# Weight units between the transposes of the normed X, and a head with X in parts and the SiLU later

## The edit

1. X is loaded by three transfers with a semaphore each (row tile 0; two halves of row tile 1), and ACT squares each part when it is there. GpSimd issues the load of the constants after X has landed, not first.
2. The SiLU of the condition moves on ACT from before the squares to behind the split of the first layer's operand, and DVE waits for it, and for the constants, only before the first `modulation`.
3. In the first block PE transposes three quarters of Xn, runs unit 0, transposes the fourth, and goes on with unit 1. In the second block it transposes two quarters, runs unit 0 and transposes the other two. The transposes use PSUM banks 4 to 7 and 2 to 5, the row products of group 0 use banks 0 and 1.
4. ACT and DVE split the units 1 and 2 of the group earlier between the parts of the operand, and DVE norms the last one (or two) of the blocks later. ACT's loop over the two layers is unrolled.
5. In the second block GpSimd issues the first 12 pieces of `w_ada` before it clears `cmp_in[0]`, not after.

```diff
@@ -94,6 +94,8 @@
...
 PLACE = (3, 2, 0, 1)
+T_BANKS = (4, 5, 6, 7, 2, 3, 4, 5)
+WQ_BANKS = (4, 5, 6, 7, 0, 1, 2, 3)
 TM_END = B_KR + 64 - (TM_G - 1) * 512
@@ -422,8 +425,11 @@
...
             sp.dma_start(ring[:, 0, :], stream[0]).then_inc(w_ready[0], 16)
-            sp.dma_start(SM[:, :], small).then_inc(loaded, 16)
-            sp.dma_start(X[:, :, :], x.rearrange("b (t p) d -> p (b t) d", p=P)).then_inc(loaded, 16)
+            sp.dma_start(SM[:, :], small).then_inc(small_ready, 16)
+            sp.dma_start(X[:, 0, :], x[0, 0:P, :]).then_inc(x_load[0], 16)
+            for half in range(2):
+                cols = slice(half * (DM // 2), (half + 1) * (DM // 2))
+                sp.dma_start(X[:, 1, cols], x[0, P:2 * P, cols]).then_inc(x_load[1 + half], 16)
             sp.dma_start(crow, cond.rearrange("p (a b) -> p a b", a=2)).then_inc(cond_ready, 16)
@@ -474,10 +480,13 @@
...
-            def rows_group(g, n, pair, cols=512, use=None, layer=None, after_first=None, place=(0, 1, 2, 3)):
+            def rows_group(g, n, pair, cols=512, use=None, layer=None, after_first=None, place=(0, 1, 2, 3), rest=()):
...
                 for s in range(R):
+                    if s == 1:
+                        for norm, part in rest:
+                            transposed(norm, part)
                     if use is not None:
@@ -524,15 +533,27 @@
...
                         for t in range(T):
-                            last = pe.transpose(ps[:, (b + first) % 8, kk * SEQ + t * P:kk * SEQ + (t + 1) * P],
+                            last = pe.transpose(ps[:, banks[b], kk * SEQ + t * P:kk * SEQ + (t + 1) * P],
                                                 Xn[:, t, k * P:(k + 1) * P], ident)
...
-            pe.wait_ge(loaded, 32)
+            def transposed(i, part):
+
+                pe.wait_ge(xn_done, i * 8 + 2 * (part + 1))
+                for b in (2 * part, 2 * part + 1):
+                    for kk in range(2):
+                        k = 2 * b + kk
+                        for t in range(T):
+                            last = pe.transpose(ps[:, T_BANKS[b], kk * SEQ + t * P:kk * SEQ + (t + 1) * P],
+                                                Xn[:, t, k * P:(k + 1) * P], ident)
+                    last.then_inc(ht_full, 1)
+
+            pe.wait_ge(small_ready, 16)
             with pe.Fori(0, LAYERS) as l:
-                prenorm(l)
+                for part in range(3):
+                    transposed(l, part)
                 for i in range(TM_G - 2):
-                    rows_group(l * LAYER_G + i, l * TM_N + i, i % 2, layer=None if i else l)
+                    rows_group(l * LAYER_G + i, l * TM_N + i, i % 2, layer=None if i else l, rest=() if i else ((l, 3),))
                 for p, cols in ((0, 512), (1, TM_END)):
@@ -660,9 +681,10 @@
...
-            prenorm(LAYERS)
+            transposed(LAYERS, 0)
+            transposed(LAYERS, 1)
             for i in range(TM2_G):
-                rows_group(G_TM2 + i, N_TM2 + i, i % 2, use=None if i else LAYERS)
+                rows_group(G_TM2 + i, N_TM2 + i, i % 2, use=None if i else LAYERS, rest=() if i else ((LAYERS, 2), (LAYERS, 3)))
             pe.wait_ge(c2_ready, 16)
@@ -965,23 +987,30 @@
...
-                act.wait_ge(x_done, T * i + 1)
+                if i == 0:
+                    act.wait_ge(x_load[0], 16)
+                else:
+                    act.wait_ge(x_done, T * i + 1)
                 f(Xn[:, 0, :], X[:, 0, :], ACT.Square, accum_out=ss2[:, 0:1]).then_inc(sq_done, 1)
                 for half in range(2):
-                    act.wait_ge(x_half if half == 0 else x_done, i + 1 if half == 0 else T * i + 2)
+                    if i == 0:
+                        act.wait_ge(x_load[1 + half], 16)
+                    else:
+                        act.wait_ge(x_half if half == 0 else x_done, i + 1 if half == 0 else T * i + 2)
                     cols = slice(half * (DM // 2), (half + 1) * (DM // 2))
...
-            def prenorm(i, use, scale, shift, first=0, weights=None):
+            def prenorm(i, use, scale, shift, banks, weights=None):
                 for part in range(4):
-                    if weights is not None and part == 3:
+                    if weights is not None and part == 2:
                         next_high(weights, 0)
+                        next_high(weights, 1)
                     b = 2 * part + 1
...
                         k = 2 * b + kk
-                        f(hT[:, k, :], ps[:, (b + first) % 8, kk * SEQ:(kk + 1) * SEQ], ACT.Identity, scale=scale(k),
+                        f(hT[:, k, :], ps[:, banks[b], kk * SEQ:(kk + 1) * SEQ], ACT.Identity, scale=scale(k),
                           bias=shift(k)).then_inc(ht_act, 1)
@@ -1035,21 +1064,24 @@
...
             high(0, 0, True).then_inc(hi_done, 1)
-            act.wait_ge(loaded, 32)
-            act.wait_ge(cond_ready, 16)
-            f(crow, crow, ACT.Silu).then_inc(c_ready, 1)
-            with act.Fori(0, LAYERS) as l:
+            for l in range(LAYERS):
                 square_sums(l)
+                if l:
+                    next_high(l * LAYER_G, 0, True)
                 for b in range(8):
-
+                    if b == 2 and l == 0:
+                        next_high(l * LAYER_G, 0, True)
+                    if b == 6:
+                        next_high(l * LAYER_G, 1)
                     act.wait_ge(ht_full, l * 8 + (b + 1))
-                    if b == 4:
-                        next_high(l * LAYER_G, 0, True)
                     for k in (2 * b, 2 * b + 1):
-                        ins = f(hh[:, k, :], ps[:, b, (k % 2) * SEQ:(k % 2 + 1) * SEQ], ACT.Copy, scale=gcol[:, k:k + 1])
+                        ins = f(hh[:, k, :], ps[:, T_BANKS[b], (k % 2) * SEQ:(k % 2 + 1) * SEQ], ACT.Copy, scale=gcol[:, k:k + 1])
                     ins.then_inc(nh_done, 1)
-                for c in range(1, R):
+                if l == 0:
+                    act.wait_ge(cond_ready, 16)
+                    f(crow, crow, ACT.Silu).then_inc(c_ready, 1)
+                for c in range(2, R):
                     next_high(l * LAYER_G, c)
@@ -1139,8 +1171,8 @@
...
             act.wait_ge(gsc_done, 1)
-            prenorm(LAYERS, LAYERS, lambda k: gsc[:, 0, k:k + 1], lambda k: mod[:, k:k + 1], weights=G_TM2)
-            for c in range(1, R):
+            prenorm(LAYERS, LAYERS, lambda k: gsc[:, 0, k:k + 1], lambda k: mod[:, k:k + 1], T_BANKS, weights=G_TM2)
+            for c in range(2, R):
                 next_high(G_TM2, c)
@@ -1442,8 +1474,10 @@
...
+            pool.wait_ge(small_ready, 16)
+            for j in range(3):
+                pool.wait_ge(x_load[j], 16)
             pool.dma_start(area(C1, CONST1_W), const1).then_inc(c1_ready, 16)
-            pool.wait_ge(loaded, 32)
             with pool.Fori(0, LAYERS) as l:
@@ -1476,8 +1510,9 @@
...
             rstd_of(LAYERS, sq_done, prs_done)
+            modulation(A_TM2 // 2, ADA_TM2)
             pl.memset(cmp_in[0], 0.0).then_inc(zeroed, 1)
-            modulation(A_TM2 // 2, ADA_TM2 + ADA_FM2)
+            modulation((A_TM2 + ADA_TM2) // 2, ADA_FM2)
             modulation(A_NSA // 2, 2)
@@ -1526,34 +1561,38 @@
...
-            def normed(i):
+            def normed(block):
+
+                cols = slice(block * 512, (block + 1) * 512)
+                for t in range(T):
+                    ts(Xn[:, t, cols], X[:, t, cols], rstd2[:, t:t + 1], None, ALU.mult).then_inc(xn_done, 1)
+
+            def prenorm(i, use, scale, shift, banks, weights=None):
                 dve.wait_ge(prs_done, i + 1)
-                for block in range(4):
-                    cols = slice(block * 512, (block + 1) * 512)
-                    for t in range(T):
-                        ts(Xn[:, t, cols], X[:, t, cols], rstd2[:, t:t + 1], None, ALU.mult).then_inc(xn_done, 1)
-
-            def prenorm(i, use, scale, shift, first=0, weights=None):
-
-                normed(i)
+                for block in range(4 if weights is None else 2):
+                    normed(block)
...
                         k = 2 * b + kk
-                        o, src = hT[:, k, :], ps[:, (b + first) % 8, kk * SEQ:(kk + 1) * SEQ]
+                        o, src = hT[:, k, :], ps[:, banks[b], kk * SEQ:(kk + 1) * SEQ]
                         ts(o, src, scale(k), shift(k), ALU.mult, ALU.add).then_inc(ht_dve, 1)
...
                 for part in range(4):
-                    if part < 3:
+                    if part < 3 and not (weights is not None and part == 1):
                         shifted(part + 1)
-                    if weights is not None and part == 3:
+                    low_part(parts[part], use, part)
+                    if weights is not None and part < 2:
+                        normed(2 + part)
+                    if weights is not None and part == 1:
                         next_low(weights, 0)
-                    low_part(parts[part], use, part)
+                        shifted(2)
```

(33 more changed lines are left out.)

## The computation

```python
def _layer(x, g_pre, ..., w_in, ...):            # first block, two layers
    h = _rms_norm(x, g_pre)
    proj = jnp.einsum('bsd,de->bse', h, w_in)     # S = 256 rows, D = 2048
    ...
    return x + _rms_norm(y, g_post)

def second_block(x, c, w_ada, b_ada, ...):
    c_act = jax.nn.silu(c)
    mod = (c_act @ w_ada[l] + b_ada[l]).reshape(B, 6, 1, D)
    shift1, scale1, gate1, shift2, scale2, gate2 = jnp.moveaxis(mod, 1, 0)
    h = rmsnorm(x, g_norm_mix[l]) * (1.0 + scale1) + shift1
    ... = split_cols(h @ w_in[l], IN_SIZES)
    ...
    x = x + gate1 * (... @ w_out[l])
    h2 = rmsnorm(x, g_norm_ffn[l]) * (1.0 + scale2) + shift2
    x = x + gate2 * peer_ffn(h2, ...)
```

## Baseline

| what | before |
|---|---|
| median of three runs | 3060.03 us |
| the profiled execution | 3059.6 us, span 3057.9 us |
| mean granted TensorE clock | 0.987 of full speed |
| PE busy | 2937.6 us (96%) |
| DVE busy | 2136.1 us (70%) |
| ACT busy | 1306.8 us (43%) |
| PE idle before the transposes of `prenorm` (L527), waiting for DVE | 77.3 us in 8 waits, of this 27.4 us at the start |
| first transpose / first product of a row projection, first layer | 27.41 us / 32.44 us |
| first transpose, second layer | 475.96 us |
| first transpose / first row product, second block | 925.04 us / 930.78 us |
| one unit of row products on PE | 24 products, 5.44 us |

### One profiled run, no edit

The page is one execution under the profiler, slowest core; times in us unless marked ns, Lnnn a source line. Parts: engine busy times, 40 slices in busy tenths (PEclk is TensorE's granted clock), DMA queues, the critical chain, the costliest instruction groups (busy, mean ns, idle before and its releaser), DMA issues.

```text
span 3057.9 us, 43944 instructions
## 1 busy us (share of the span) xinstructions
PE 2937.6 (96%) x16000; PEld 2487.5 (81%) x16000; DVE 2136.1 (70%) x2797; ACT 1306.8 (43%) x1638; POOL 332.3 (11%) x322
## 2 busy tenths in 40 slices
PE   6999999999999999999999999999999999999997
PEld 5888778888787888887888788888888888877786
DVE  5576666587666667687469688546885478888745
ACT  4343444343444334364445444444444444444343
POOL 0011001011001000120059700000000000000001
PEclk9999999999999999799999999999999999999999
DMA  7858276757376777337444555555545555445453
GB/s 281 283 212 293 113 278 216 279 211 270 137 276 236 251 289 284 142 112 247 174 156 167 178 179 178 180 193 190 179 172 185 192 181 177 178 176 176 171 192 137
DMA packets 99455, 620.59 MB, mean 203 GB/s; under 512 B 11024, under 2 KB 11152, under 8 KB 36752
## 3 DMA queue, kind: packets, MB, share of 16 engines
q1 hardware_dynamic: 70400, 509.88, 47.0%
q0 software_dynamic: 28944, 109.26, 10.0%
HBM read 616.99 MB, written 2.10 MB: 202 GB/s over the span
## 4 chain that ended last, share of the span: by engine, by line
PE 82%; DVE 7%; issue 3%; ACT 3%; POOL 2%; DMA 2%; DVEq 0%; POOLq 0%; SPq 0%; ACTq 0%
PE ps L513 24%; PE ps L863 17%; PE ps L515 12%; PE ps L492 6%; PE ps L494 6%; PE ps L493 6%; PE ps L903 6%; POOL wl L1513 2%; DVE wl L1580 2%; DMA aring<-in_ada 1%; ACT BIG L964 1%; ACT wh L964 1%; PE ps L830 1%; PE ps L654 1%; PE ps L708 1%
## 5 line engine op out<-in xcount | busy, mean ns | idle before, releaser
L964 ACT ACTIVATE wh<-ring 128x2048 fp32r<-128x2048 f32 (+1 forms) x499 | 897.1, 1804 | 1379.1 <-PE ps L515 725.8
L1580 DVE TENSOR_TENSOR wl<-ring,wh 128x2048 fp32r<-128x2048 f32 (+1 forms) x434 | 988.4, 2277 | 669.1 <-ACT wh L964 395.8
L513 PE MATMUL ps<-hhl,wh 128*128 128x512 f32 x3712 | 1320.0, 399 | 28.7 <-DVE wl L1580 15.2
L515 PE MATMUL ps<-hhl,wl 128*128 128x256 f32 x3712 | 1041.1, 280 | 0.0
L513 PEld LDWEIGHTS ps<-hhl,wh 128*128 128x128 f32 x3712 | 698.6, 188 | 195.8 <-DVE wl L1580 17.7
L515 PEld LDWEIGHTS ps<-hhl,wl 128*128 128x128 f32 x3712 | 703.4, 189 | 0.1
L492 PE MATMUL ps<-wh,hhl 128*128 128x512 f32 (+1 forms) x864 | 335.0, 388 | 7.2 <-DVE wl L1580 5.4
L494 PE MATMUL ps<-wh,hhl 128*128 128x512 f32 (+1 forms) x864 | 331.9, 384 | 0.0
L493 PE MATMUL ps<-wl,hhl 128*128 128x512 f32 (+1 forms) x864 | 331.8, 384 | 0.0
L1596 DVE SCALAR_TENSOR_TENSOR aring<-aring,BIG 128x1024 f32<-128x1024 f32 x192 | 233.7, 1220 | 25.6 <-DMA aring<-in_ada 23.9
L863 PE MATMUL ps<-wh,stage_h 128*128 128x512 f32 x760 | 203.5, 390 | 4.1 <-issue 1.9
(11 more groups left out here) (261 smaller groups left out, 2599.7 us busy)
## 6 DMA issues: line engine op xcount, KB each, us to landing
ring<-in_stream SPq DMA_DIRECT2D x480, 1024.0 KB, 4.8
aring<-in_ada POOLq DMA_DIRECT2D x192, 512.0 KB, 5.0
X<-in_x SPq DMA_DIRECT2D x1, 2048.0 KB, 11.8
BIG<-in_nbr_bias POOLq DMA_DIRECT2D x2, 1024.0 KB, 5.6
BIG<-in_g_post POOLq DMA_DIRECT2D x2, 1024.0 KB, 5.2
out<-X SPq DMA_DIRECT2D x4, 512.0 KB, 3.8
BIG<-in_decays POOLq DMA_DIRECT2D x2, 768.0 KB, 5.6
BIG<-in_cond SPq DMA_DIRECT2D x1, 1024.0 KB, 13.8
```

The source lines that it names most:

```text
L513: mm(ps[:, 4 + c, :], wh[:, c % 2, w], hhl[:, k, :, :].rearrange("p a b -> p (a b)"), start=(k == 0), stop=False, skip_group_check=True)
L515: last = mm(ps[:, 4 + c, 0:SEQ], wl[:, c % 2, w], hh[:, k, :], start=False, stop=(k == KD - 1), skip_group_check=True)
L964: return nc.scalar.activation(o, i, func, **kw)
L1580: return tt(blocks(wl[:, c % 2, :], cols), blocks(ring[:, c, :], cols), blocks(wh[:, c % 2, :].bitcast(F32), cols), ALU.subtract)
```

## Timing with the edit

About level: a run takes 0.37% less time than it did.

| what | before | after |
|---|---|---|
| median (runs) | 3061.99 us (20) | 3050.68 us (20) |
| lowest to highest | 3055.53 to 3073.72 us | 3042.10 to 3058.55 us |
| ratio, 95% interval | | 0.9963 (0.9955 to 0.9972) |
| span of the profiled execution | 3057.9 us | 3045.4 us |
| mean granted TensorE clock | 0.987 | 0.989 |

The account below looks back on a forecast made before the run. TensorE was taken as the limit almost everywhere, so only its idle time could be saved: about 10 us in the head + 0.3 (second layer) + 1 (second block) = 11.3 us, giving 3048.7 us, range 3044.5 to 3052.8 us.

Parts of the forecast that it names:

- Norming starts near 15.3 to 16.2 us: Head, first layer: DVE starts to norm X then instead of at 26.47 us, 10.3 to 11.2 us gained.
- The SiLU's cost on the old path: Head before: ACT waits for the condition until 16.16 us, loads a table, makes the SiLU, squares X from 20.68 us.
- 0.5 to 1 us of waiting before the fourth quarter's transposes: Head: second unit's split stands between the operand's parts, fourth block normed behind it; 0.5 to 1 us taken off the gain.
- Unit 3's slack of about 1 us behind the late SiLU: Head: the SiLU, 3 to 4.5 us on ACT, comes before unit 3's split, whose slack is about 1 us.
- Second layer 0.3 us: Second layer: the transposes follow each other without a gap, so only 0.3 us gain expected from interleaving.
- Second block about 1 us: Second block: transposes starting earlier and the lost 1.11 us wait before the second unit give about 1 us.
- Kept to the end: Whole kernel: everything behind is limited by TensorE, so the 11.3 us gain should last to the end, giving 3048.7 us.

## Afterwards

### Why the prediction was right, and in which steps it was not

**The main cause: DVE starts to norm X 11.12 us earlier (15.35 us instead of 26.47 us), and PE, the limit of all that follows, has its first group of products done 10.18 us earlier (44.32 us instead of 54.50 us).** With the head alone changed and nothing interleaved that gain was 9.92 us, and the kernel took 3051.73 us against 3060.00 us, ratio 0.9976 (0.9964 to 0.9989); with the interleaving alone it took 3059.57 us, ratio 0.9994 (0.9981 to 1.0007). Measured for the whole change: 3050.68 us against 3061.99 us, 11.3 us less, ratio 0.9963 (0.9955 to 0.9972). Predicted were 11.3 us less than 3060.03 us, which was the median of the first three runs: 3048.7 us.

- **"Norming starts near 15.3 to 16.2 us."** It started at 15.35 us. X's last part landed at 12.41 us (said: 11.8 us). Put back one at a time into the changed kernel, the SiLU ahead of the squares cost 6.88 us, the constants ahead of X 1.94 us, X in one transfer 1.79 us. These don't simply add up, as each hides part of another. Taken one after the other the 11.12 us are: 2.86 us from the kernel before (26.47 us) to one with ACT's loop unrolled, a single wait ahead of the SiLU and the rest of the head as it was (23.61 us), both table loads being off the path there; 1.38 us by X in parts and the constants behind X while the SiLU still stood ahead (22.23 us); and 6.88 us by moving the SiLU.
- **The SiLU's cost on the old path: the wait for the condition, a table load and the SiLU, up to the squares at 20.68 us.** The end was read rightly, but there were two table loads, and the second belonged to the entry of ACT's loop over the layers. With only that loop unrolled it was gone, and from SiLU to squares it took 1.82 us instead of 3.22 us.
- **"0.5 to 1 us of waiting before the fourth quarter's transposes."** About the right size, from the wrong mechanism. PE didn't wait: unit 0 ran from 21.25 us, and the transposes followed at 26.79 us. Between the norm and group 0, 0.94 us were lost (11.12 minus 10.18), and this was in PE's own work. The first 24 transposes took 4.96 us up to the first product, nearly as long as all 32 had taken before (5.03 us), and the other eight added 0.79 us; about 0.2 us more went in units 1 and 3. A transpose took 421 ns in the mean between 18 and 20 us, and 272 ns at 26.8 us, although the DMA engines were equally full in both stretches. Before, transposes took 421 ns as well at 28.5 to 30 us, but only 273 ns from 31 us on: PE spent less of its transposing at the slow pace. With the head alone changed it spent more, and the 32 transposes took 6.41 us.
- **Unit 3's slack of about 1 us behind the late SiLU.** There was none left: its low part was ready at 38.50 us, PE's weight load waited 0.23 us for it, and about 0.1 us was lost.
- **"Second layer 0.3 us."** Not there: from the end of the layer before to the finished group 0, three executions without the interleaving took 40.63 us in the mean, five with it 40.80 us. At the same mean granted clock of 0.96 it was 40.19 and 40.29 us without, 40.32 to 40.61 us with it. Moving transposes behind a unit takes no work from PE, and PE's only wait there, for the norm, stayed (4.2 us before, 4.3 us after).
- **"Second block about 1 us": this step failed.** 43.49 us without, 43.21 us with the interleaving, so about 0.3 us in the mean; in the three of the five executions with a granted clock as high as without it (0.92 to 0.96) it was 0.8 us, and in the other two (0.88) a loss. In the changed kernel's own trace the first transposes did start sooner after DVE began (0.94 us instead of 2.40 us), as GpSimd no longer cleared memory at the same time, and the wait of 1.11 us ahead of unit 1 was gone. But PE then waited 2.69 us for the split of the first quarter, and unit 0 took 7.14 us, in part at the lower clock. The prediction counted two waits that went and didn't look for the one that would come.
- **"Kept to the end."** As far as the runs can show. The head alone gave 8.3 us at the end (interval 3.4 to 11.0 us), which holds the 9.92 us of its trace. For the whole change it was 10.2 us at the first group and 12.5 us between the spans of the two profiled executions. The 2.3 us between them are no part of the change that could be found: 1.6 us of them lie between 384 and 463 us of the kernel before, which took 78.24 us there at a granted clock of 0.98, where the changed one took 76.64 us at 1.00 for the same units. In the kernel before the clock fell to 0.50 in part of that stretch; of the six other kernels that were run, three had such a fall near the same place and three had none.

So the sum of 11.3 us met the measured 11.3 us by luck in part, as two of its terms (0.3 and 1 us) are mostly missing. What the rows bear out is about 10.2 us in the head and some 0.3 us in the second block, less than its executions differ by; the rest lies within the interval of 8.6 to 13.8 us.

### What to carry to other kernels

Look at what the first long chain waits for, one item at a time: here a function whose result was needed only behind the first two units, constants that were needed later still, and a transfer that could have been used in parts stood ahead of the norm. In a kernel that is bound by one engine from its first product to its last, nearly all of such a gain comes back at the end: of 11.1 us at the norm 10.2 us were left at the first finished group, and 11.3 us (8.6 to 13.8 us) were measured. Filling an engine's program in another order gains only where that engine was idle; ask what it will wait for when the filler is used up, and at which clock it then runs.

### What the runs showed of the hardware that was not expected

- **The granted clock of the head's rows doesn't show the slow transposes.** The changed kernel's stretch from 16.0 to 21.2 us, where a transpose took 421 ns:

```profile
16.00:21.20 5.20, 4.91 (x23) 4.91 (x24) 3.55 (x9) 3.74 (x7) 1.14 (x2) 1.00 1.01 422
26.70:27.60 0.90, 0.90 (x11) 0.81 (x9) 0.90 (x4) 0.55 (x1) 0.00 (x0) 1.00 1.02 419
```

  Both stretches read 1.00 (2.4 GHz) and have the DMA engines equally full, but the durations of the first are those of 926 to 928 us in the kernel before, where the clock reads 0.50 and a transpose also took 421 ns. In all eight traces PE had done nothing until its first transpose. That the clock was at its lower level (1.2 GHz) there is therefore read from durations, not from the clock's column. The trace's first clock record starts at 21.17 us in the changed kernel, at 30.66 us in the kernel before and at 22.18 us with the head alone, just where the durations fall, and ahead of it the column reads 1.00 for want of a record. The Trainium skill (TensorE: Matmul & The Clock Gate, Seeing it yourself) warns that the clock's trace events have been unreliable on trn2; what misleads here is narrower, a missing record and not a false one.

- **A table load can hide under a wait, or stand behind it.** It was issued at 7.7 to 7.8 us, under the wait for the condition, in the two kernels with the SiLU ahead of the squares and one wait ahead of it, and at 15.8 to 16.2 us, behind it, in the two with two waits. That the number of waits decides it was not tested alone.
- **Three transfers on one queue landed later than one with the same bytes:** the last part of X at 12.41 us (12.21 us with the head alone), the whole at 11.36 us, in one execution each. The first part was there at 8.96 us, so the parts still gained 1.79 us.
- **GpSimd's clearing of 128 x 1920 values (1.69 us) held up VectorE's norm beside it.** In the second block the first of the norm's eight instructions (128x512) took 1.82 us in the three traces where the clearing ran beside it, against about 0.48 us for the others; in the five where it came later the longest of the eight took under 0.5 us.
